# One-layer streaming encoder: MLP over 512 tokens instead of 256, weights tiled by the host, the sample's mixer moved ahead of the prompt

## What was changed

- Tiles of attention stay at 256 tokens; the MLP now takes two of them, 512 tokens (`ST`), at a time. Each weight piece is 4 KB a partition and is loaded 16 times instead of 32.
- The up-projection's matmul streams 512 tokens for each weight load; the down-projection's weight operand is a block of 128 tokens and streams 256 output columns (`down`): a quarter of the columns is finished for all four token blocks, in two banks, before the next quarter starts.
- Squared ReLU is two ScalarE passes (`relu2`), the second from PSUM to `hidT`; VectorE had done the square.
- The mixer's projections of the next two tiles are woven by `run_main`, one group between MLP groups as soon as they are ready by the cost model, through both halves of the MLP. `feeder` loads and norms the next rows. Residual buffers `xh` go from 3 x 2 to 2 x 4 blocks.
- The sample is mixed first, and its rows and normed rows are spilled to HBM until the last pass. Weights come tiled by the host; `WIN` and `WOUT` are staged as f32 through `hidT`, then the MLP weights are cast. The mixer's gain is folded into `WIN`.
- Also changed: one conv buffer with the context kept apart, and the conv product reuses `tmpy`.

```diff
--- before.py
+++ after.py
+ST = 512
...
-    win_d = din("win", [D, IN_DIM])
-    wout_d = din("wout", [D, D])
-    wup_d = din("wup", [D, D_FF])
-    wdn_d = din("wdn", [D_FF, D])
+    win_d = din("win", [3, 128, 8, 768])
+    wout_d = din("wout", [4, 128, 2, D])
+    wup_d = din("wup", [16, 128, 8, 256])
+    wdn_d = din("wdn", [16, 128, 8, 256])
...
-        ring = Rot(sb, "ring", 4, [128, 4096], BF16)
-        hidT = sb("hidT", [128, 32, MT], BF16)
+        ring = Rot(sb, "ring", 4, [128, 2048], BF16)
+        hidT = sb("hidT", [128, 32, ST], BF16)
...
-        h1nT = sb("h1nT", [128, 8, MT], BF16)
-        r_h1nT = [Res("h1nT%d" % s) for s in range(2)]
+        h1nT = sb("h1nT", [128, 8, ST], BF16)
+        r_h1nT = [Res("h1nT%d" % s) for s in range(4)]
...
+        def stage_weights():
+            flat = hidT[:].rearrange("p f t -> p (f t)").bitcast(F32)
+            pieces = [(win_d[c][:, 2 * i:2 * i + 2, :], WIN[:, 2 * i:2 * i + 2, c * 768:(c + 1) * 768], r_WIN[c][2 * i:2 * i + 2],
+                       gmix[:, 2 * i:2 * i + 2], r_small["gmix"]) for c in range(3) for i in range(4)]
+            pieces += [(wout_d[q], WOUT[:, 2 * q:2 * q + 2, :], r_WOUT[2 * q:2 * q + 2], gout[:, 2 * q:2 * q + 2],
+                        r_small["gout"]) for q in range(4)]
+            for n, (src, dst, rw, g, rg) in enumerate(pieces):
+                w = src.shape[2]
+                slot = n % 4
+                stg = flat[:, 2048 * slot:2048 * slot + 2 * w].rearrange("p (k c) -> p k c", k=2)
+                rs = r_hidT[8 * slot:8 * slot + 2]
+                yield from on("sp", lambda e: e.dma_start(out=stg, in_=src), writes=rs, dma=True, chan=("stg", slot))
+                yield from on("act", lambda e: e.activation(out=dst[:, 0, :], in_=stg[:, 0, :], func=AF.Copy,
+                                                            scale=g[:, 0:1]), reads=[rs[0], rg], writes=[rw[0]])
+                yield from on("dve", lambda e: e.tensor_scalar(out=dst[:, 1, :], in0=stg[:, 1, :], scalar1=g[:, 1:2],
+                                                               scalar2=None, op0=ALU.mult),
+                              reads=[rs[1], rg], writes=[rw[1]])
+                wdone[0] = n + 1
...
+        ring_state = {"pending": [], "left": 32 * NS, "n": 0}
+
+        def casts():
+            while wdone[0] < 16:
+                yield S.now + 0.3
+            yield from till("pool", r_WOUT)
+            for m in range(2):
+                for i in range(16):
+                    src = (wup_d, wdn_d)[m][i].rearrange("p k c -> p (k c)")
+                    dst = wsc[m][i].rearrange("p k c -> p (k c)")
+                    P.add("pool", lambda e: e.dma_start(out=dst, in_=src), reads=r_WOUT, writes=[r_wsc[m][i]], dma=True)
...
+        def relu2(bt, br, w, dst, rd):
+            P.add("act", lambda e: e.activation(out=bt[:, 0:w], in_=bt[:, 0:w], func=AF.Relu), writes=[br])
+            P.add("act", lambda e: e.activation(out=dst, in_=bt[:, 0:w], func=AF.Square), writes=[br] + rd)
...
+            def up(f):
+                if f % 2 == 0:
+                    cur["w"] = take_wload(0, f // 2)
                 wt, wr = cur["w"]
-                f0 = piece * 4 + pair * 2
+                bt, br = dense_bank()
+                for k in range(8):
+                    P.add("pe", lambda e: e.matmul(bt[:], lhsT=wt[:, k, (f % 2) * 128:(f % 2) * 128 + 128],
+                                                   rhs=h1nT[:, k, :], start=(k == 0), stop=(k == 7)),
+                          reads=[wr] + r_h1nT, writes=[br])
+                S.pump()
+                relu2(bt, br, ST, hidT[:, f, :], [r_hidT[f]])
...
-                rt, rr = rtmp.get()
-                P.add("act", lambda e: e.activation(out=rt[:], in_=bt[:], func=AF.Relu), writes=[br, rr])
-                rv = rt[:].rearrange("p (a c) -> p a c", a=2)
-                P.add("dve", lambda e: e.tensor_tensor(out=hidT[:, f0:f0 + 2, :], in0=rv, in1=rv, op=ALU.mult),
-                      reads=[rr], writes=[r_hidT[f0], r_hidT[f0 + 1]])
...
+            def down(q, fo, b):
+                pick()
+                if b == 0:
+                    cur["w"] = take_wload(1, 4 * q + fo)
+                wt, wr = cur["w"]
+                bi = pair[b // 2]
+                ob, obr = bank[bi], r_bank[bi]
+                o = ob[:, (b % 2) * 256:(b % 2) * 256 + 256]
+                for k in range(8):
+                    f = 8 * fo + k
+                    P.add("pe", lambda e: e.matmul(o, lhsT=hidT[:, f, 128 * b:128 * b + 128], rhs=wt[:, k, :],
+                                                   start=(f == 0 and b % 2 == 0), stop=(f == 31 and b % 2 == 1)), reads=[wr, r_hidT[f]],
+                          writes=[obr])
+                S.pump()
+                if fo == 3 and b % 2 == 1:
+                    for i in range(2):
+                        xs_ = sup.xb[b - 1 + i][:, 256 * q:256 * q + 256]
+                        P.add("dve", lambda e: e.tensor_tensor(out=xs_, in0=ob[:, 256 * i:256 * i + 256], in1=xs_, op=ALU.add),
+                              writes=[obr, sup.r_xb[b - 1 + i]])
+                if b == 3 and not sup.extra:
+                    issue_wload()
+                if q == 3 and fo == 3 and b == 3:
+                    dense.extend(pair)
...
+            for q in range(4):
+                for fo in range(4):
+                    for b in range(4):
+                        out.append((lambda: True,
+                                    lambda b=b, fo=fo: r_hidT[8 * fo:8 * fo + 8] + (next_w() if b == 0 else []),
+                                    lambda b=b: ibank(b), lambda q=q, fo=fo, b=b: down(q, fo, b)))
...
+        def spill(tl):
+            yield from norm_to_T(tl.xb[0], tl.r_xb[0], 64, gmlp, r_small["gmlp"], h1nT, r_h1nT[0], 0)
+            yield from on("sp", lambda e: e.dma_start(out=hs_s, in_=tl.xb[0][0:64, :]), reads=[tl.r_xb[0]],
+                          writes=[r_hs_s], dma=True)
+            yield from on("sp", lambda e: e.dma_start(out=h1s_s, in_=h1nT[:, :, 0:64]), reads=[r_h1nT[0]],
+                          writes=[r_h1s_s], dma=True)
...
+            def q_ok():
+                return wdone[0] >= 4 and tl.a_done and (pv is None or all("scored" in a for a in pv.ablk))
+
+            def c_ok():
+                return wdone[0] >= 12 and (pv is None or (pv.cstat and (pv.prev is None or all(pv.prev.fdone))))
...
+        def run_main(mlp, mix):
+            mlp, mix = list(mlp), list(mix)
+            since = 9
+            while mlp or mix:
+                use = False
+                if mix and mix[0][0]():
+                    pre, need, banks, f = mix[0]
+                    use = not mlp or (since >= 1 and P.ready("pe", need(), banks()) <= max(P.t["pe"], S.now) + 0.3)
+                if use:
+                    mix.pop(0)
+                    since = 0
+                elif mlp:
+                    pre, need, banks, f = mlp.pop(0)
+                    since += 1
+                else:
+                    S.step(S.first())
+                    continue
+                S.front(need(), banks())
+                f()
+                S.sync()
+
+        def feeder(su, prev2):
+            for tl in su.tiles:
+                for s in range(2):
+                    b = 2 * (tl.t % 2) + s
+                    while prev2 is not None and not prev2.jdone[b]:
+                        yield S.now + 0.3
+                    yield from load_x(tl, s)
+                yield from stage_A(tl)
...
+        sth = S.spawn(sample_prep())
+        bth = S.spawn(prep_bias())
+        prep_late()
+        S.spawn(casts())
+        S.spawn(feeder(sups[0], None))
+        run_main([], mix_groups(stl, "q") + mix_groups(mt, "q"))
         for j in range(4):
             for g in range(2):
                 r0 = 32 * j + 16 * g
                 P.add("sp", lambda e: e.dma_start(out=VmT[r0:r0 + 16, j, g * 64:(g + 1) * 64],
                                                   in_=Vm_sb[:, g * 64:(g + 1) * 64]),
                       reads=[r_Vm], writes=[r_VmT[2 * j + g]], dma=True)
-        prep_late()
-        prep_mlp_weights()
-        S.join(S.spawn(stage_A(tiles[0])))
-        sample_prep()
+        run_main([], mix_groups(stl, "c") + mix_groups(mt, "c"))
+        run_main([], mix_groups(tiles[0], "qc") + mix_groups(tiles[1], "qc"))
...
+        for p in range(1, NS + 1):
+            cur, su = (sups[p] if p < NS else None), sups[p - 1]
+            for tl in su.tiles:
+                S.join(tl.mth)
+                S.join(*tl.hth)
+            if cur is not None:
+                S.spawn(feeder(cur, sups[p - 2] if p >= 2 else sup_x))
...
+            mix = [g for tl in cur.tiles for g in mix_groups(tl, "qc")] if cur is not None else []
+
...
+            run_main(hg + i_groups(su), mix)
+            su_j = [S.spawn(stage_J(su.xb[b], su.r_xb[b], 128, su.ydst(b), su, b)) for b in range(4)]
...
```

(168 more changed lines are left out.)

458 lines of the change are left out of this document (175 added, 283 removed).

## The computation

```python
D_MODEL = 1024; SEQ = 8192; CONV_DIM = 512; N_HEADS = 8; N_KV_HEADS = 2; HEAD_DIM = 64; D_FF = 4096
hp = concat([meta_tokens (16 rows), x_prompt])
# group (i), the prompt
yc, ya, ... = prompt_mixer(rms_norm(hp, norm_mix), w_in, conv_w, attn_sinks, rel_bias_table)
#   in-projection 1024 -> 2304 (b, c, u, q, k, v); y_conv = b * conv3(c * u);
#   attention over a window of two past chunks of 64 and the own one, 16 meta rows, learned sinks
hp = hp + concat([rms_norm(yc, g_conv), rms_norm(ya, g_attn)]) @ w_out
hp = hp + square(relu(rms_norm(hp, norm_mlp) @ w_up)) @ w_down
# group (ii), the sample: the same with a cache of keys and values and a conv state
hs = hs + merge(...);  hs = hs + sq_relu_mlp(rms_norm(hs, norm_mlp), w_up, w_down)
y_prompt = rms_norm(hp, norm_final)[:, 16:];  y_sample = rms_norm(hs, norm_final)
```

## The kernel as it stood

| what | value |
|---|---|
| time, median of 3 runs | 3448.48 us (3446.81 to 3452.92) |
| the profiled execution | 3480.25 us, span of its slowest core 3478.7 us |
| spans of the eight cores | 3271.6 to 3478.7 us |
| mean granted TensorE clock, by core | 0.926 (the slowest core) to 0.950 |
| PE / DVE / ACT / POOL busy | 2778.5 (80%) / 1776.3 (51%) / 1099.0 (32%) / 315.8 us (9%) |
| chain that ended last | PE 64%, DMA 21%, DVE 4%, ACT 3% |
| DMA | 708.29 MB, mean 204 GB/s; weight pieces land in 7.1 to 7.3 us, `h1nT` transposes in 18.5 us, `xsT` transposes in 11.1 us, rows of x in 8.8 us (medians) |

### Its profile

One profiled execution on the slowest core, in us unless ns is written; L12 is line 12 of the kernel. 1 busy time (PEld: TensorE's weight loads), 2 busy tenths in 40 slices (PEclk: granted clock), 3 DMA queues, 4 the chain that ended last, 5 costly groups with the idle time before them and its releaser, 6 DMA issues.

```text
span 3478.7 us, 73150 instructions; the slowest of 8 cores (3271.6 to 3478.7 us)
## 1 busy us (share of the span) xinstructions
PE 2778.5 (80%) x20194; PEld 1890.2 (54%) x20324; DVE 1776.3 (51%) x3284; ACT 1099.0 (32%) x2999; POOL 315.8 (9%) x604
## 2 busy tenths in 40 slices
PE   0026999799787877989997998987798797787948
PEld 0014766466455545656665665664465565455625
DVE  0016566466455544656665665654465564444642
ACT  0004333233233222333333333332233342223321
POOL 2000111011000000101110110100010010000200
PEclk9977999899898999999998999998899898898979
DMA  9973788889988898979888889889997889998734
GB/s 168 120 125 95 241 255 245 189 248 254 176 199 203 191 196 211 212 215 252 249 228 197 252 250 202 258 199 203 195 223 206 199 249 183 190 190 196 221 96 161
DMA packets 399221, 708.29 MB, mean 204 GB/s; under 512 B 298440, under 2 KB 311104, under 8 KB 333280
## 3 DMA queue, kind: packets, MB, share of 16 engines
q0 software_dynamic: 90800, 558.57, 56.0%
q1 hardware_dynamic: 308016, 145.03, 28.2%
HBM read 621.28 MB, written 51.61 MB: 193 GB/s over the span
## 4 chain that ended last, share of the span: by engine, by line
PE 64%; DMA 21%; DVE 4%; another core or an unknown queue 3%; ACT 3%; SPq 2%; issue 2%; DVEq 0%; ACTq 0%; POOL 0%; POOLq 0%
PE p_bank L1001 23%; PE p_bank L1068 19%; DMA s_h1nT<-s_xsb 15%; PE p_bank L647 11%; PE p_bank L943 6%; PE p_bank L906 2%; SPq L615 2%; PE p_bank L854 2%; DMA s_xsT<-s_xsb 1%; DMA s_ring<-wout 1%; ACT s_Sb L868 1%; DMA s_ring<-wdn_s 1%; DMA s_PT<-s_Pn 1%; DVE s_xsb L612 1%
## 5 line engine op out<-in xcount | busy, mean ns | idle before, releaser
L1001 PE MATMUL p_bank<-s_h1nT,s_ring 128*128 128x256 bf16 x8192 | 976.9, 278 | 238.1 <-DMA s_h1nT<-s_xsb 238.1
L1068 PE MATMUL p_bank<-s_ring,s_hidT 128*128 128x512 bf16 x4028 | 954.5, 387 | 128.1 <-DMA s_ring<-wdn_s 100.2
L1001 PEld LDWEIGHTS p_bank<-s_h1nT,s_ring 128*128 128x128 bf16 x8192 | 812.1, 100 | 376.0 <-issue 246.2
L1068 PEld LDWEIGHTS p_bank<-s_ring,s_hidT 128*128 128x128 bf16 x4096 | 397.5, 99 | 624.2 <-issue 194.3
L647 PE MATMUL p_bank<-s_xsT,s_WIN 128*128 128x256 bf16 (+2 forms) x4560 | 524.3, 271 | 227.6 <-DMA s_xsT<-s_xsb 168.5
L647 PEld LDWEIGHTS p_bank<-s_xsT,s_WIN 128*128 128x128 bf16 x4560 | 435.3, 99 | 289.9 <-issue 231.3
L1006 ACT ACTIVATE s_rtmp<-p_bank 128x512 f32<-128x512 f32 x512 | 297.5, 593 | 633.8 <-PE p_bank L827 271.6
L1008 DVE TENSOR_TENSOR s_hidT<-s_rtmp 128x512 bf16<-128x512 f32 x512 | 338.9, 686 | 181.8 <-ACT s_rtmp L1006 158.1
L979 POOL DMA_DIRECT2D s_ring<-wup_s x256 | 135.3, 529 | 1622.0 <-PE p_bank L647 1085.7
L947 DVE SCALAR_TENSOR_TENSOR s_xh<-p_bank,s_stat,s_xh 128x512 f32<-128x512 f32 x260 | 194.7, 749 | 167.0 <-PE p_bank L943 158.9
L868 ACT ACTIVATE s_Sb<-s_Sb,s_st 128x273 f32<-128x273 f32 (+1 forms) x528 | 268.1, 511 | 18.2 <-DVE s_st L860 13.2
(11 more groups left out here) (96 smaller groups left out, 1711.9 us busy)
## 6 DMA issues: line engine op xcount, KB each, us to landing
s_ring<-wup_s POOLq DMA_DIRECT2D x256, 1024.0 KB, 7.3
s_ring<-wdn_s POOLq DMA_DIRECT2D x256, 1024.0 KB, 7.1
s_xh<-xp SPq DMA_DIRECT2D x64, 512.0 KB, 8.8
yp<-s_xh SPq DMA_DIRECT2D x64, 512.0 KB, 10.5
wup_s<-wup POOLq DMA_DIRECT2D x8, 1024.0 KB, 102.3
wdn_s<-wdn POOLq DMA_DIRECT2D x8, 1024.0 KB, 187.3
s_WIN<-win POOLq DMA_DIRECT2D x3, 1536.0 KB, 32.5
s_ring<-wout SPq DMA_DIRECT2D x4, 1024.0 KB, 34.8
```

Source lines behind the costliest of these rows:

```text
L1001: P.add("pe", lambda e: e.matmul(bt[:, i * 256:(i + 1) * 256], lhsT=wt[:, k, fi * 128:(fi + 1) * 128], rhs=h1nT[:, k, :], start=(k == 0), ...
L1068: P.add("pe", lambda e: e.matmul(ob[0:n, :], lhsT=hT[:, fx, c0:c0 + n], rhs=wt[:, kc, half * 512:(half + 1) * 512], start=(piece == 0 and ...
```

## Timing with the edit

The edit saved 8.6% of the run time.

The kernel after takes 3148.74 us (median of 4) beside 3447.64 us for the kernel before: a ratio of 0.9138 with a 95% interval of 0.911 to 0.9166, some 299 us less. The forecast was 3040 us in a range of 2910 to 3200: the direction and the range held, the gain was a quarter smaller than forecast.

The account below looks back on a forecast made before the run. TensorE was taken to set the steady time, waiting for DMA where idle. 3448 less 220 (waits), plus 30 (quarters), less 120 (start), 65 (end) and about 30 (clock) gave some 3040 us, 8 times in 10 between 2910 and 3200.

Parts of the forecast that it names:

- TensorE's work stays as it is: Both MLP projections: same columns and weight loads after the change, so the two matmul groups keep their 977 and 955 us.
- VectorE and ScalarE stayed clear of this load: Whole kernel: VectorE loses the squares and ScalarE gains them, and neither comes near TensorE's load.
- some 220 of the 336 us of steady waits come back: Steady part: of TensorE's waits, 236 us for transposed rows and 100 us for down-projection weights, some 220 us return.
- adding the quarters from two banks: Down-projection: 64 places where the next quarter waits for VectorE, estimated at half a microsecond each, 30 us lost.
- the MLP begins at about 200 us instead of 320: Start: weights staged first and casts behind, so both first tiles and the sample are mixed earlier; some 120 us won.
- the end wins 50 to 80 us: End: the sample's mixing, leaving TensorE idle 46 us of 100, goes with part of its own work; 65 in the sum.
- about 30 us for a steadier clock: Whole kernel: a steadier clock takes about 30 us off the time.
- The way it might have ended on the other side: Tile boundaries: second tile's mixer unfinished when the down-projection ends, 16 waits of some 40 us, 3480 us; slower: chance 0.04.

## Review

### Why the prediction was right in direction and range, and wrong about the start

**Main cause of the gain.** The kernel before streamed all MLP weights once per 256 tokens, and this kept the DMA engines 88 to 89% busy in the steady part. The transposes that bring normed rows to TensorE go through the same engines (GpSimd's queue, mostly weights, took 56% of the 16 engines' time over the whole run, the queue with the transposes 28%), landed in 18.5 us, and TensorE waited 236 us for them and 100 us for weights. Taking two tiles per pass halves the bytes, the transposes land in 4.7 us, and some 320 of these 336 us are gone. This is shown, not argued: loading only half of each weight piece, with nothing else of the old kernel changed, brought it from 3463 to 3071 us and the wait for these rows to 2.4 us. With half of the bytes in unchanged row length it took 3075 us; with all of the bytes in the new row length it took 3540 us beside 3462 us for the kernel before in that comparison. The two queues of the kernel before (packets, MB, share of the 16 engines):

```profile
q0 software_dynamic: 90800, 558.57, 56.0%
q1 hardware_dynamic: 308016, 145.03, 28.2%
```

In the chain of the kernel before, one boundary reads (start us, us, what):

```profile
1233.51 14.80 DMA s_xsT<-s_xsb
1248.39 1.16 ACT s_xsb L608 x2
1250.23 1.29 DVE s_xsb L612
1251.65 32.66 DMA s_h1nT<-s_xsb
1284.55 3.22 PE p_bank L1001 x16
```

and one in the kernel after:

```profile
1408.12 4.76 DMA s_h1nT<-s_xsb
...
1413.02 7.03 PE p_bank L1052 x24
```

The Trainium skill, page "DMA: Bandwidth & Descriptors", section "Issuing engines are not separate DMA queues", says that DMAs issued from the scalar, sync or gpsimd engine all run on the same 16 DMA engines and interleave. The traces agree: bytes taken from GpSimd's queue made SyncE's transposes three to four times as quick (18.5 to 5.2 us).

Whether a transpose waits in these engines or at HBM was not tested apart. One run speaks for the engines: with a second copy of every weight piece, to HBM, added to the new kernel, HBM was read and written at 243 GB/s (193 in the kernel before), but DMA moved 184 GB/s (204 before), and the transposes to `h1nT` landed in 9.0 us, not in 18.5.

**Step by step.**

- *Forecast: TensorE's work stays as it is, 977 and 955 us for the two groups.* Right: the up-projection takes 929 us in 512 columns, the down-projection 984 us in 256, together 1913 against 1931 us; all of PE 2774.7 against 2778.5 us. VectorE and ScalarE stayed clear of this load, as said: 1447 and 1403 us.
- *Forecast: some 220 of the 336 us of steady waits come back.* Right in kind, too small: 17 us are left of the 336. In all, the idle time from the first up-projection matmul to 3300 us was 378 us before; from there to 3000 us it is 99 us after, 279 us less.
- *Forecast: adding the quarters from two banks makes 64 waits for VectorE of half a microsecond, about 30 us.* The wait is there, and was priced too high: 11 us in 12 waits before the down-projection. No row stood behind the half microsecond.
- *Forecast: the MLP begins at about 200 us instead of 320, some 120 us won.* This step failed. It began at 361 us. The idle time of TensorE before it is 259 us (361 less 102 busy) against 267 us (320 less 53.5 busy): two tiles and the sample are mixed there instead of one tile, but only 8 us of idle time were won. The forecast took the casts of the MLP weights to run behind this work at no cost; in fact they stopped it. From their issue at 129 us on, the 32 casts kept the DMA engines busy until about 280 us, and a transpose of the first tile's softmax stood in SyncE's queue for 114.75 us, with all transposes behind it. Leaving out half of the casts shortened that to 48.9 us, began the MLP at 287 us and brought the whole to 3079 us, 70 us less. What the other half of the casts still costs was not measured. The kernel before had the same work at its start: its casts were issued by 20 us and kept the engines busy until shortly after 200 us, and a small load behind them on GpSimd's queue, issued at 108 us, landed some 120 us later. The change moved this stretch and did not remove it.
- *Forecast: the end wins 50 to 80 us.* Nearly: from 3300 us on the kernel before was idle for 56 us, the kernel after for 11 us in its last 144 us, 45 us less. The sample's own work did not go; it moved to the start.
- *Forecast: about 30 us for a steadier clock.* Not seen in the sum, and no row stood behind it: the steady granted clock rose from 0.94 to 0.98, but from 100 to 400 us, where TensorE was busy for 17 to 73 of each 100 us, it stood at 0.56 to 0.78, and PE's busy time fell by 4 us only.
- *The way it might have ended on the other side:* a wait of some 40 us at each boundary of two tiles, because the second tile's mixing would not be ready. It did not come: TensorE waited 27 us for these rows in the whole program, at most 7.5 us at once. Weaving the projections into the up-projection alone cost 66 us more in one execution, so the weaving through both halves helps, but by a fifth of the gain. The price put on this way, 3480 us, does not quite follow either: 3448 and 640 less 600 is 3488, and the 600 was not worked out.

**How the sum came out.** Between the two profiled executions the steady part gave 279 us instead of the 190 of the forecast (220 less 30), the start 8 instead of 120, the end 45 instead of 65, and busy time fell by 4 instead of the 30 put on the clock: some 335 instead of 405. Against the medians it was 299, because the profiled execution before lay 31 us above its median and the one after 5 us below. That the time lies well inside the range is in part luck: the steady part gave back most of what the start did not.

**The schedule by itself.** The old schedule with half of the weight bytes (3071 us) is quicker than the new kernel (3149 us). Their ratios to the kernel before, 0.888 and 0.914, lie clear of each other. That run computes with old weights, so it can't stand in for the kernel: halving the bytes needs the reuse over 512 tokens. But it says that at this traffic the new order of work is no gain in itself: from 1000 to 2000 us the old order kept TensorE busy 994 us at a granted clock of 1.00, the new one 959 us at 0.98. Of the 75 us between their profiled executions 48 are busy time of TensorE and 27 idle time: the new order idles 77 us more in the steady part, in small waits for ScalarE and VectorE (23 to 30 us each for the conv statistics and the residual add), and wins back 9 us at the start and 41 us at the end. Why the same columns took 48 us longer was not looked into. With half of the casts left out the new kernel draws about level, at 3079 us. An MLP over 512 tokens in the old order was not tried.

### What to carry to other kernels

When a wait is put down to a small transfer, look at what else the DMA engines carry in that stretch: here the cure for slow transposes was fewer weight bytes, found quickest by loading half of them and leaving the rest alone. A bulk transfer at the start is not free just because its data isn't needed yet: give its own duration (here some 150 us for the 32 casts) a term in the sum, see which small transfers on the critical path are issued after it, and put it behind them or cut it. When a change moves traffic and schedule together, test each in the kernel before, since the larger rewrite may owe its whole gain to the simpler half.

### What the runs showed of the hardware

- One transpose on SyncE's queue took 114.75 us to issue beside 32 casting DMAs of 512 KB on GpSimd's queue, and landed at about 280 us, when the DMA engines' share fell from 0.8 to 0.5 and then to 0.14. The Trainium skill, page "DMA: Bandwidth & Descriptors", section "Queues, rings and completion order", says that each DMA engine takes turns between the queues that have work, a packet at a time. By that alone a transpose would be slowed, but would not have to last as long as the casts do; in this trace two transposes landed at about the end of the casts, and with half of the casts the issue took 48.9 us instead of 114.75. In the kernel before, whose casts were 16 DMAs of 1 MB, transposes beside them landed in 42.1 us at most. What makes the difference stays open.
- Halving the weight bytes narrowed the spread of the eight cores in the profiled executions: 207 us before (3271.6 to 3478.7), 24 us after, 10 us in the old schedule with half of the bytes.
- In the steady part (1000 to 2000 us) TensorE's granted clock was the higher the less it idled: 0.94 with 13% idle, 0.98 with 4%, 1.00 (which is 2.4 GHz) with under 1%. That is no rule for all stretches: in the first 100 us it stood at 1.00 in both kernels, with TensorE idle for 99 and 83 us, and from 180 to 270 us of the kernel after, with no matmul at all, at 0.50, the lower level of 1.2 GHz.
